# Moving row sums, sample columns and one state update to other places in the heads of an mLSTM kernel

**Profiler page.** How to read it: one execution, slowest core, us unless ns; L and a number is a source line. 1 busy time by engine, 2 the same in 40 slices (tenths; PEclk the granted TensorE clock), 3 DMA queues, 4 the chain that set the end, 5 groups by cost and what they waited for, 6 DMA issues and landing times. The chain is left out here.

```text
span 1160.1 us, 15794 instructions
## 1 busy us (share of the span) xinstructions
PE 1046.9 (90%) x5942; PEld 750.5 (65%) x5942; DVE 624.9 (54%) x1050; ACT 401.4 (35%) x705; POOL 300.1 (26%) x208
## 2 busy tenths in 40 slices
PE   5899999997786849999799699999999999997998
PEld 3677777775333448898768258764867395734776
DVE  4645555665367469998433644354534562456332
ACT  4434443432100022334254434352345234413210
POOL 5434434321000033343242223232323133010000
PEclk9999999998888869999799899999999999997999
DMA  9212333344477433456328786486648754943221
GB/s 245 73 57 62 85 92 91 92 164 163 154 245 260 146 45 110 148 184 213 95 75 278 247 311 216 160 272 225 202 161 295 259 170 161 322 164 147 73 73 74
DMA packets 144092, 191.73 MB, mean 165 GB/s; under 512 B 21798, under 2 KB 85142, under 8 KB 142454
## 3 DMA queue, kind: packets, MB, share of 16 engines
q1 hardware_dynamic: 130782, 157.05, 41.1%
q0 software_dynamic: 6000, 24.35, 7.0%
q10 hardware_dynamic: 7240, 9.39, 2.3%
HBM read 135.66 MB, written 55.22 MB: 165 GB/s over the span
## 5 line engine op out<-in xcount | busy, mean ns | idle before, releaser
L1942 DVE SCALAR_TENSOR_TENSOR state<-state,s_all,outer 128x1024 f32<-128x1024 f32 x64 | 83.4, 1329 | 95.6 <-ACT outer L1776 81.1
L2089 PE MATMUL col_ps<-h_hi,ring_hi 128*128 128x260 f32 x448 | 130.3, 291 | 0.0
L2089 PE MATMUL col_ps<-h_hi,ring_lo 128*128 128x260 f32 x448 | 127.7, 285 | 0.0
L2089 PE MATMUL col_ps<-low,ring_hi 128*128 128x260 f32 x448 | 127.7, 285 | 0.0
L629 PE MATMUL pj<-w_hi_a,h_hi_a 128*128 128x512 f32 x256 | 107.3, 419 | 4.8 <-POOL w_lo_a L454 4.6
L629 PE MATMUL pj<-w_lo_a,h_hi_a 128*128 128x512 f32 x256 | 102.2, 399 | 0.0
L629 PE MATMUL pj<-w_hi_a,h_lo 128*128 128x512 f32 x256 | 101.9, 398 | 0.0
L454 POOL TENSOR_TENSOR w_lo_a<-w_in,w_hi_a 128x1024 fp32r<-128x1024 f32 x32 | 77.8, 2454 | 90.9 <-ACT w_hi_a L329 49.9
L2089 PEld LDWEIGHTS col_ps<-h_hi,ring_hi 128*128 128x128 f32 x448 | 86.1, 192 | 7.6 <-issue 7.5
L1776 ACT ACTIVATE outer<-v_bcast,k_cols 128x512 f32<-128x512 f32 x128 | 82.0, 713 | 25.4 <-DVE state L1942 11.4
L1395 PE MATMUL xm_ps<-h_hi_c,w_col_hi 128*128 128x260 f32 x304 | 88.4, 291 | 0.0
(11 more groups left out here) (322 smaller groups left out, 2084.9 us busy)
## 6 DMA issues: line engine op xcount, KB each, us to landing
state<-in_state_C SPq DMA_DIRECT2D x64, 512.0 KB, 5.9
out_C_sample<-state SPq DMA_DIRECT2D x64, 512.0 KB, 6.2
w_in<-in_a_w_in SPq DMA_DIRECT2D x64, 256.0 KB, 4.1
ring_raw<-in_m_w_in POOLq DMA_DIRECT2D x28, 512.0 KB, 7.4
shared<-in_m_w_in SPq DMA_DIRECT2D x20, 512.0 KB, 4.6
k_pages<-in_cache_k SPq DMA_DIRECT2D x16, 512.0 KB, 7.7
v_bcast<-keep_v_rows SPq DMA_DIRECT2D x32, 256.0 KB, 8.0
keep_xm_keep<-xm SPq DMA_DIRECT2D x4, 1040.0 KB, 6.8
```

The source lines that it names most:

```text
L1942: nc.vector.scalar_tensor_tensor(out=state[:, i % 4], in0=state[:, i % 4], scalar=s_all[:, 0, h, b:b + 1], in1=outer[:, g], op0=ALU.mult, ...
L2089: last = nc.tensor.matmul(col_ps[:, u % 4, 0:HALF], a[n % RING][:, k, :], b[:, k, s * HALF:(s + 1) * HALF], start=(k == 0 and j == 0), sto ...
```

**Old kernel.**

| | value |
|---|---|
| time, median of 3 runs | 1159.54 us |
| the profiled execution | 1161.8 us |
| its span in the trace | 1160.1 us |
| PE busy | 1046.9 us (90%) |
| DVE busy | 624.9 us (54%) |
| ACT busy | 401.4 us (35%) |
| POOL busy | 300.1 us (26%) |
| DMA, mean over the span | 165 GB/s |

**Reference program.**

```python
M_WIDTH = 2048; M_HEADS = 4; M_HEAD_DIM = 512

# mlstm_chunkwise, one step (the kernel treats all 512 prompt rows as one chunk)
S = jnp.einsum('bhtd,bhsd->bhts', qc, kc) * jnp.exp(Dm - m_t[..., None])
a = jnp.exp(inter - m_t)
num = jnp.einsum('bhts,bhse->bhte', S, vc) + a[..., None] * jnp.einsum('bhtd,bhde->bhte', qc, C)
qn = jnp.sum(S, axis=-1) + a * jnp.einsum('bhtd,bhd->bht', qc, n)        # row sums
h = num / jnp.maximum(jnp.abs(qn), jnp.exp(-m_t))[..., None]
C_new = a_end[..., None, None] * C + jnp.einsum('bhsd,bhse->bhde', kc * decay[..., None], vc)
n_new = a_end[..., None] * n + jnp.einsum('bhs,bhsd->bhd', decay, kc)

# mlstm_layer
q = headwise(xc, w_q); k = headwise(xc, w_k); v = headwise(xm, w_v)     # blocks of 4 channels
hc, C, n, m = mlstm_chunkwise(q, k * (M_HEAD_DIM ** -0.5), v, i_pre, f_pre, C0, n0, m0)
hc = hc * jax.nn.sigmoid(og.astype(jnp.float32)).reshape(B, T, M_HEADS, M_HEAD_DIM)
mu = jnp.mean(hc, axis=-1, keepdims=True)
var = jnp.mean(jnp.square(hc - mu), axis=-1, keepdims=True)
hn = ((hc - mu) * lax.rsqrt(var + EPS)).reshape(B, T, M_WIDTH) * out_g.astype(jnp.float32)
out = ((hn + skip * xc) * jax.nn.silu(z)).astype(x.dtype)
```

**Modification.** Three pieces of work change place; none is added or left out. `prepare_columns` becomes the last part of `prepare`, so the sample columns follow the sample rows directly, ahead of column 2 and not behind it. The row sums go from behind column 0 to the start of `values(h, 0)`, without their own wait for the last scores. On VectorE, `new_state(h, b0 + 2)` goes from ahead of `sample_columns` and `sample_n` to behind them.

```diff
@@ vector, in the loop over heads
                 if more:
                     blocks(h + 1)
                 new_state(h, b0 + 1)
-                new_state(h, b0 + 2)
                 if more:
                     dve.wait_ge(toks_done, TOKS * h + PR + 3)
                     sample_columns(h + 1, tok_ps[:, (PR + 2) % 2, :]).then_inc(toks_dve, 1)
...
                 else:
                     dve.wait_ge(toks_done, TOKS * h + PR + 3)
                     dve.sem_inc(toks_dve, 1)
+                new_state(h, b0 + 2)
                 new_state(h, b0 + 3)
                 new_state(h, b0 + 4)
@@ tensor, prepare
                 free_tok(h - 1, PR + 1)
                 sample_row(h, 2, tok_ps[QUADS[0], (PR + 1) % 2, :]).then_inc(toks_done, 1)
-
-            def prepare_columns(h):
-
-                if h > LAST:
-                    return
                 free_tok(h - 1, PR + 2)
                 sample_cols(h, tok_ps[:, (PR + 2) % 2, :]).then_inc(toks_done, 1)
@@ tensor, row sums and values
-            def row_sums(h):
-
-                sem, n = tok_count(h, SC + NT - 1)
-                pe.wait_ge(sem, n)
-                need(pe, n_taken, h)
-                for r in range(NT):
-                    for s in range(r + 1):
-                        nc.tensor.matmul(q_ps[:, r:r + 1], st[:, s, r * P:(r + 1) * P], one[:], start=(s == 0),
-                                         stop=(s == r))
-
             def values(h, t):
 
                 u = NUM + t
                 free_tok(h, u)
+                if t == 0:
+                    need(pe, n_taken, h)
+                    for r in range(NT):
+                        for s in range(r + 1):
+                            nc.tensor.matmul(q_ps[:, r:r + 1], st[:, s, r * P:(r + 1) * P], one[:], start=(s == 0),
+                                             stop=(s == r))
@@ tensor, in the loop over heads
                 column(h, 0)
                 sample_q(h, b0)
-                row_sums(h)
                 column(h, 1)
                 sample_q(h, b0 + 1)
                 prepare(h + 1)
                 column(h, 2)
                 sample_q(h, b0 + 2)
-                prepare_columns(h + 1)
                 column(h, 3)
```

**Forecast.** TensorE was taken to set the pace, with no work removed, only waits and low-clock stretches moved. 1159.5 - 3 - 4.5 + 1.8 + 4 = 1158 us, range 1151 to 1164 us.

**Effect.** Run time went up by 0.68%.

The changed kernel is slower: 1162.35 us, the median of 22 runs (1156.6 to 1168.63), against 1154.05 us for the kernel before, the median of 22 runs (1150.29 to 1163.92). The ratio is 1.0068, with a 95% interval of 1.0049 to 1.0088, so some 8 us. A ratio is taken over the runs of both kernels and can differ a little from the quotient of the two medians beside it; where a difference in us is given beside a ratio, it is the ratio's share of some 1154 us. The 1159.54 us of before were three runs, and the profiled execution of before (1161.8 us) was one of its slowest.

What follows compares the result with a forecast made beforehand.

Steps and rivals of the forecast that it cites:

- VectorE's later third update: VectorE's third state update, moved later, keeps head 0's wait of 8.3 us at its length; only in the slower case.
- the line for the other side: Strongest slower case: all clock dips return at column 2 and values, head 0's wait stays: 1167 us.
- The gain in head 0: TensorE reaches head 0's later columns earlier, the fourth state update and state transfers move ahead: 3 us saved.
- The gain of 1.5 us a head in column 1: Column 1 without the row sums ahead regains about 1.5 us a head; 4.5 us in the other three heads.
- The stall of 0.9 us in three heads: TensorE waits before the sample columns for ScalarE's buffer: some 0.9 us per head, 1.8 us in heads 1 and 2.
- About four falls of the clock elsewhere: Clock dips behind rows, stall and columns or in the values: 1.5 us each, some hidden, 4 us cost.

Runs made afterwards that it cites:

- the one at 1.0091: The changed kernel with the row sums alone put back behind column 0: 1161.81 us, ratio 1.0091 to the kernel before.

**Why the prediction was wrong.**

The prediction was 1158 us, 1.5 us faster than the 1159.54 us at hand, with 1151 to 1164 us as its range. Measured were 1162.35 us against 1154.05 us, so it missed the direction. The base itself stood high: three runs gave 1159.54 us, 22 runs 1154.05 us. That the new time lies inside the range is luck of that base: against 1159.54 us the range allowed at most 4.5 us more, and the change cost 8.3 us.

**The main cause, the largest of three, is the later place of the third state update on VectorE, behind the normaliser of the next head's samples.** With the sample columns moved but spared their stall (written to a free part of another PSUM buffer), the kernel took 0.9988 of before. When only the state update was moved as well, it took 1.0077 (1.0054 to 1.01), that is 9 us more than before. Adding the moved sums (1.0064) and the stall (1.0068) to that made it no slower. Over all four pairs of kernels that differ in this move alone it costs 0.0056 +- 0.0015, some 6.4 us, the stall 0.0026, and the moved sums nothing. In the changed kernel itself, putting the update back alone gave 1.0036 in place of 1.0068: about half of the loss goes, 0.0032, give or take 0.003, and the other half stays with the moved columns, their stall and the sums.

Measured against TensorE's column 2 in head 0 the update is hardly later than in the kernel before: it starts 3.3 us behind the start of that column, and 2.8 us before. But the sample columns (1.95 us) now run ahead of column 2 and not behind it, so TensorE gets to the gate sooner. In the four kernels with the columns moved and the update ahead of `sample_columns`, the update started 0.0 to 1.2 us behind column 2. The move gives that lead away.

Step by step:

- **"VectorE's later third update" stood only in the line for the other side, as what would keep head 0's wait at its length; in the sum it was put at nothing.** This is the step that failed. The update's end releases the store of its half and, behind that in SP's program, the issue of a broadcast of sample values; ScalarE's outer product waits for that transfer, the gate's activations stand behind the outer product, and TensorE's transposes behind them. In a trace with this move and no stall, TensorE waited 10.2 us for the gate, against 2.4 us with the update in its old place, and ScalarE 21.4 us for broadcasts, against 10.0 us. In the changed kernel's own trace the gate's wait is only 4.3 us, against 4.1 us before. What the traces show with the stall beside it is head 0, where the third values product starts 1.8 us later than with the update put back (1.2 us where the sums stand in their old place). The timed cost there is 0.0032 and 0.0045, 4 to 5 us, so the rest of it is timed, not traced.
- **The gain in head 0, put at 3 us.** It came out, in the one pair of traces: head 0 took 125.0 in place of 128.1 us. The mechanism was right too: from the start of the head the fourth state update came 4.6 us sooner, and TensorE's wait ahead of the third values product, for VectorE's normalisation of the first, fell from 8.3 to 3.3 us. With the state update put back the third values product came another 1.8 us sooner.
- **The gain of 1.5 us a head in column 1 (at full clock without the row sums ahead of it), 4.5 us outside head 0.** This term was mis-sized: a slow window of head 0 was carried over to all heads. In the trace of before, columns 1 of heads 2 and 3 ran at full clock, 5.9 us, so outside head 0 there was one slow column, 1.4 us. Over the six traces with the sums ahead of column 1 it was slow in 10 of 24 heads, and in none of 20 with the sums elsewhere.
- **The stall of 0.9 us in three heads, ahead of the sample columns, for a buffer that ScalarE empties.** Right: 0.88, 0.90 and 0.90 us, on TensorE's path. Its effect in time was 0.0026 on average, some 3 us.
- **About four falls of the clock elsewhere, 4 us.** Too few and too small: there were six in the changed kernel's trace, in both places named: behind the stalled sample columns and behind the moved sums. Column 2 took 7.4 us in place of 5.9 us in two heads. The first two values products, up to the next `sample_q`, took 4.45, 4.24, 5.40 and 4.45 us in place of 2.77 us. Together that is 3.0 + 7.5 = 10.5 us, of which 8.8 us lie outside head 0; the 1.7 us in head 0 stand ahead of its wait. In heads 1 to 3 this accounts for the pair of traces: -1.4 + 1.8 + 8.8 = 9.2 us, where the trace has 9.3 us more and the prediction's terms gave 1.3 us. So in this one pair the slow clock is most of the loss, and the state update shows in head 0 alone. Column 2 fell only where stall and columns stood together: in 8 of 12 heads with both, in none of 12 with the columns but no stall, and in none of 3 with the stall but no columns. The values fell in 14 of 20 heads with the sums ahead of them, and in 1 of 24 without.
- **The sums' place as a whole** cost nothing that the runs can show: the four pairs that differ in it alone, with the columns moved, lie between -0.0023 and +0.0020. The sums make the values slow where they made column 1 slow before, so the slow values of one trace don't make them the cause.

Why the broadcast was slow is only argued. In head 2 of the trace with the state update moved and no stall, two stores of a state half, two loads and the broadcast were issued within 3.6 us, and the broadcast took 9.7 us until ScalarE could use it. The Trainium skill, "Trainium Kernel Development and Optimization", Key Constraints, states that transfers issued from the SP, ACT and POOL queues run on the same 16 DMA engines and interleave. By that rule, issuing the broadcast from another queue would save only time of issue. The trace fits in so far as the DMA engines were busy at a share of 0.99 in that stretch (884.4 to 894.0 us), but it doesn't test the rule: no run here issued the broadcast elsewhere.

**What to carry to other kernels.**

Before an instruction is moved back on an engine that looks idle, follow its semaphore through the queue that waits for it: here a VectorE update whose own result TensorE needed late held back a transfer, and through ScalarE's program order the output gate, which TensorE needed at once. Where a move frees time ahead of a wait, look at what else in the same change uses it up. Read a gain per head in every head of the trace, not in one or two, and time moves that depend on each other in all combinations: three moves alone and together told what no single trace could. A wait of 0.9 us between thin matmuls can cost more than its length where the clock falls behind it (column 2 was 1.5 us slower in 8 of 12 heads), and a free part of a PSUM buffer took it away.

**What the runs showed of the hardware.**

The instructions alone did not settle the granted clock. Column 1 behind the row sums ran at 0.77 in two heads of before and at 1.00 in the other two, and which heads were slow changed from kernel to kernel though the instructions around it were the same: heads 0 and 1 in before, 2 and 3 with the sample columns moved, 0 and 3 with them moved and no stall. What decides it stays open. The Trainium skill, "TensorE: Matmul & The Clock Gate", What's actually happening, names two levels, 1.2 and 2.4 GHz. The trace agrees: matmuls of column 1 in head 0 of before started 0.215 us apart while slow and 0.12 us apart after, and the records of all eleven traces hold no third level.

A slow stretch costs about 1.5 us in a column and 1.7 us in the values. No kernel was profiled twice, but over 31 executions of the changed kernel, the 22 timed ones among them, the mean granted clock lay between 0.937 and 0.955, and the slowest (1173.49 us) was the one at 0.937. The start of head 0 lay anywhere from 570.4 to 578.0 us in the eleven traces, though the code ahead of it was the same. So one profiled execution can't settle a question of 5 us. The heads' own time, from the first query product, followed the timed ratios only roughly: 452.7 us for the kernel at 0.9988, 456.5 us for before, 462.8 us for the changed one, 463.8 us for the one at 1.0077, but 460.1 us for the one at 1.0091.
